# Conditioning weight groups and the application of scale and shift around the input products of a decoder step

## What was changed

Four weight groups (shift and scale of the first half) are multiplied ahead of the input products, two before and two after the row transposes; the other eight go one by one after the four `u` blocks and the first four `q` blocks. Row tiles are transposed after normalisation alone. Scale and shift rows are transposed on TensorE into `modT` (channels on partitions) and applied to `hT` per partition: by VectorE for four of the eight channel blocks of the prompt, by ScalarE for the other four, by GpSimd for the sample tokens. The round trip through `mods` for these two rows is gone. The bias tables move behind the first `u` block. Groups 4 to 11 all use slot 3; `x` is loaded ahead of group 1 and the first group of `w_in` right behind group 3. The remaining conditioning rows are kept in strips of nine partitions (`adaS`), and their biases and gains are loaded on GpSimd's queue.

```diff
@@ -65,26 +65,26 @@
         fills.append((key, who, bank))
 
     fill(("cT",), "D")
-    for g in range(4):
-        fill(("ada", g), "D")
-    for n in range(3):
-        fill(("gtab", n), "D")
-    for n in range(7):
-        fill(("stab", n), "A")
-    for g in range(4, 8):
+    for g in range(2):
         fill(("ada", g), "D")
     for t in range(TILES):
         for h in range(2):
             fill(("hT", t, h), "AD"[h])
-        if t < 4:
-            fill(("ada", 8 + t), "D")
-    fill(("state",), "D")
-    for c in range(4):
+    for g in range(2, 4):
+        fill(("ada", g), "D")
+    fill(("modT",), "D")
+    for n in range(10):
+        c = n % 4 if n < 4 else n - 4
         for h in range(2):
-            fill(("u", c, h), "AD"[h])
-    for c in range(6):
-        for h in range(2):
-            fill(("q", c, h), "AD"[h])
+            fill(("u" if n < 4 else "q", c, h), "AD"[h])
+        if n == 0:
+            fill(("state",), "D")
+            for m in range(3):
+                fill(("gtab", m), "D")
+            for m in range(7):
+                fill(("stab", m), "A")
+        if n < 8:
+            fill(("ada", 4 + n), "D")
     for g in (0, 1, 2):
         for t in range(TILES):
             fill(("k", g, t), "AD"[t % 2])
@@ -268,8 +268,9 @@
 
 
 def loads():
-    out = [(("ada", g), g % 4) for g in range(12)]
-    out += [(("in", g), g % 4) for g in range(6)] + [(("in", 6), 3)]
+    out = [(("ada", g), g) for g in range(4)] + [(("in", g), g) for g in range(3)]
+    out += [(("ada", g), 3) for g in range(4, 12)]
+    out += [(("in", 3), 3), (("in", 4), 0), (("in", 5), 1), (("in", 6), 3)]
     caches = [("c0", 0), ("c1", 0), ("c1", 1)] + [("c2", q) for q in range(4)]
     out += [(("K",) + key, n) for key, n in zip(caches, (0, 1, 2, 0, 1, 2, 0))]
...
@@ -746,46 +749,27 @@
-            load(("ada", 1))
             sp.dma_start(xall[:, 0:PT_, :], x_prompt[0].rearrange("(t p) d -> p t d", p=P)).then_inc(x_in, 16)
             sp.dma_start(xall[0:NS, PT_, :], x_sample.rearrange("b t d -> (b t) d")).then_inc(x_in, 16)
+            load(("ada", 1))
+            sp.dma_start(ada01[0:9, :], b_ada[:, 0:2 * D].broadcast_to([9, 2 * D])).then_inc(badd_in, 16)
+            sp.dma_start(gain0[0:9, :], g_pre_mix.broadcast_to([9, D])).then_inc(badd_in, 16)
             load(("ada", 2))
             load(("ada", 3))
+            load(("in", 0))
             sp.dma_start(oh_top[0:BINS, :], onehot_top).then_inc(onehots_in, 16)
             sp.dma_start(oh_smp[0:BINS, :], onehot_smp).then_inc(onehots_in, 16)
             sp.dma_start(relT[0:32, :], rel_bias).then_inc(onehots_in, 16)
...
-            for g in range(4, 7):
-                load(("ada", g))
-
-            sp.wait_ge(mods_rows, 1)
-            sp.dma_start(mods[:, 0:2, :], ada[0:9, 0:2 * D].rearrange("p (a b) -> p a b", b=D)).then_inc(mods_out, 16)
-            sp.wait_ge(mods_out, 16)
+            sp.dma_start(staterow[0:NB * PSTATE, :], state_pool[0].rearrange("b t c -> (b t) c")).then_inc(state_in, 16)
+            load(("in", 1))
+            load(("ada", 4))
+            load(("in", 2))
+            sp.dma_start(pscale[:], pool_scale[0].rearrange("(m p) -> p m", p=P), allow_slow_non_contiguous=True
...
-            spread(modb, (1, 0), modb_in)
-            for g in range(7, 12):
-                load(("ada", g))
-            sp.dma_start(staterow[0:NB * PSTATE, :], state_pool[0].rearrange("b t c -> (b t) c")).then_inc(state_in, 16)
-            for g in range(4):
-                load(("in", g))
@@ -795,10 +779,15 @@
             for n, h0, h1 in ((0, 0, 4), (1, 4, 8), (2, 8, 12), (0, 12, 20)):
                 sp.dma_start(sbias[h0:h1].rearrange("h t k -> h (t k)"),
                              stab[h0:h1, n * NT * NK:(n + 1) * NT * NK]).then_inc(tables_out, 16)
-            sp.wait_ge(mods_rows, 2)
-            sp.dma_start(mods[:, 2:6, :], ada[0:9, 2 * D:6 * D].rearrange("p (a b) -> p a b", b=D)).then_inc(mods_out, 16)
-            for g in range(4, 7):
+            for g in range(5, 12):
+                load(("ada", g))
+            for g in range(3, 7):
                 load(("in", g))
+                if g == 4:
+                    sp.wait_ge(mods_rows, 2)
+                    for j in range(4):
+                        sp.dma_start(mods[:, 2:6, :].rearrange("r q (a j c) -> j r (q a) c", a=2, j=4)[j],
+                                     adaS[32 * j:32 * j + 9]).then_inc(mods_out, 16)
 
             sp.wait_ge(tables_out, 16 * 8)
@@ -991,14 +980,27 @@
                 pool.wait_ge(pool_step, steps[0])
 
 
-            for t in range(TILES):
-                n = parts(t)
-                s = t // PT_
-                pool.wait_ge(hA_ready, t + 1)
-                if t == 0:
-                    pool.wait_ge(modb_in, 16 * 4)
-                pool.tensor_tensor(hbuf[0:n, t % 2, :], hbuf[0:n, t % 2, :], modb[0:n, 2 + s, :],
-                                   ALU.add).then_inc(h_ready, 1)
+            for j in range(4):
...
+            wait_emptied(pool, ("hT", PT_, 0))
+            wait_emptied(pool, ("hT", PT_, 1))
+            wait_emptied(pool, ("modT",))
+            new = hT[:, :, SEQ:TOK].rearrange("p k (b t) -> p k b t", b=NB)
+            link(pool.tensor_tensor(new, new, modT[:, 1, :, 1:9].unsqueeze(3).broadcast_to([P, KD, NB, NT]), ALU.mult))
+            pool.tensor_tensor(new, new, modT[:, 0, :, 1:9].unsqueeze(3).broadcast_to([P, KD, NB, NT]),
+                               ALU.add).then_inc(ht_pool, 1)
@@ -1194,35 +1195,36 @@
             act.activation(stat[:, 0, :], stat[:, 0, :], ACT.Sqrt).then_inc(root_ready, 1)
-            for n in range(7):
-                w = min(480, 3 * NT * NK - 480 * n)
-                empty(("stab", n), stab[0:20, 480 * n:480 * n + w], lambda b: b[0:20, 0:w])
-
-
             act.wait_ge(rn_ready, 1)
             for t in range(TILES + 1):
                 if t < TILES:
                     r = parts(t)
-                    if t >= 2:
-                        wait_fill(act, ("hT", t - 2, 1))
-                    act.activation(hbuf[0:r, t % 2, :], xall[0:r, t, :], ACT.Copy,
+                    act.activation(xall[0:r, t, :], xall[0:r, t, :], ACT.Copy,
                                    scale=stat[0:r, 0, t:t + 1]).then_inc(xn_ready, 1)
                 if t >= 1:
                     u = t - 1
                     r = parts(u)
                     empty(("hT", u, 0), hT[:, 0:4, toks(u)],
                           lambda b: b[:, 0:4 * r].rearrange("p (k n) -> p k n", k=4))
-
-            act.wait_ge(mods_rows, 2)
+            wait_emptied(act, ("modT",))
+            wait_emptied(act, ("hT", PT_, 1))
+            for k in range(4, KD):
+                v = hT[:, k, 0:SEQ]
+                ins = act.activation(v, v, ACT.Identity, scale=modT[:, 1, k, 0:1], bias=modT[:, 0, k, 0:1])
+            ins.then_inc(ht_act, 1)
             for c in range(4):
                 empty(("u", c, 0), uext[:, c, 16:304], lambda b: b[:, 0:288])
+                if c == 0:
+                    for n in range(7):
+                        w = min(480, 3 * NT * NK - 480 * n)
+                        empty(("stab", n), stab[0:20, 480 * n:480 * n + w], lambda b: b[0:20, 0:w])
             for c in range(6):
...
@@ -1508,24 +1510,25 @@
             def ada_group(g):
                 bank = wait_fill(dve, ("ada", g))
                 for j in range(4):
-                    v = ada[0:9, 512 * g + P * j:512 * g + P * (j + 1)]
-                    ins = dve.tensor_tensor(v, bank[32 * j:32 * j + 9, 0:P], v, ALU.add)
+                    strip = slice(32 * j, 32 * j + 9)
+                    v = ada01[0:9, 512 * g + P * j:512 * g + P * (j + 1)] if g < 4 else adaS[strip, g - 4, :]
+                    ins = dve.tensor_tensor(v, bank[strip, 0:P], v, ALU.add)
                 ins.then_inc(emptied["D"], 1)
 
-            def ada_row(q, gain, plus, mark):
-
-                v = ada[0:9, q * D:(q + 1) * D]
+            def ada_row(q, gain, plus):
+
                 wait_emptied(dve, ("ada", 2 * q + 1))
-                ins = dve.scalar_tensor_tensor(v, v, plus, gains[0:9, gain * D:(gain + 1) * D], ALU.add, ALU.mult)
-                if mark:
-                    ins.then_inc(mods_rows, 1)
+                for j in range(4):
+                    strip = slice(32 * j, 32 * j + 9)
+                    v = adaS[strip, 2 * q - 4:2 * q - 2, :]
+                    ins = dve.scalar_tensor_tensor(v, v, plus, gainS[strip, gain, :].rearrange("p (a c) -> p a c", a=2),
+                                                   ALU.add, ALU.mult)
+                return ins
 
             def norm_root(st, sums, roots):
@@ -1535,52 +1538,57 @@
...
-            for g in range(4):
-                ada_group(g)
-            ada_row(1, 0, 1.0, True)
+            ada_group(0)
             norm_root(stat[:, 0, :], TILES, 1)
-            for n in range(3):
-                empty(("gtab", n), gtab[0:20, n * GW:(n + 1) * GW], lambda b: b[0:20, 0:GW])
```

(231 more changed lines are left out.)

## The program it belongs to

```python
ada = jnp.einsum('bd,de->be', jax.nn.silu(c), w_ada) + b_ada
sh_m, sc_m, gt_m, sh_f, sc_f, gt_f = jnp.split(ada[:, None, :], 6, axis=-1)
m, new_state = mixer(rms_norm(x, g1) * (1 + sc_m) + sh_m)
x = x + gt_m * rms_norm(m, g2)
f = moe(rms_norm(x, g3) * (1 + sc_f) + sh_f, *moe_w)
x = x + gt_f * rms_norm(f, g4)
# the mixer begins with z = h @ w_in, split into pool channels, queries, keys, values and gates
```

## Baseline

| what | value |
|---|---|
| median of 3 runs | 1850.89 us (1842.18 to 1851.36) |
| profiled execution | 1849.39 us, its span 1847.6 us |
| TensorE (PE) busy | 1665.6 us, 90% of the span |
| VectorE / ScalarE / GpSimd busy | 488.9 / 340.4 / 269.7 us |
| chain that ended last, by engine | PE 81%, SP queue 7%, DMA 5%, VectorE 3% |
| mean granted TensorE clock | 0.948 |

### Its profile

One profiled execution on the slowest core, in us unless ns is written; L12 is line 12 of the kernel. 1 busy time (PEld: TensorE's weight loads), 2 busy tenths in 40 slices (PEclk: granted clock), 3 DMA queues, 4 the chain that ended last, 5 costly groups with the idle time before them and its releaser, 6 DMA issues.

```text
span 1847.6 us, 22748 instructions
## 1 busy us (share of the span) xinstructions
PE 1665.6 (90%) x7475; PEld 1038.8 (56%) x7476; DVE 488.9 (26%) x1001; ACT 340.4 (18%) x817; POOL 269.7 (15%) x511
## 2 busy tenths in 40 slices
PE   3599998998899899999979999999999999999920
PEld 2277886787677677745544444554444444444410
DVE  1330000257411111136841111111111111111149
ACT  2110000357330000014201111111111111111101
POOL 0120240032000000000011222222222222222200
PEclk7699999999899999999989999999999999999965
DMA  9972569432696952061155778876887788888466
GB/s 286 321 250 33 138 242 336 144 123 97 214 289 228 311 163 76 0 223 39 68 209 206 303 283 329 325 295 228 325 324 269 267 307 321 317 312 315 161 264 230
DMA packets 149263, 423.45 MB, mean 229 GB/s; under 512 B 20782, under 2 KB 86190, under 8 KB 121687
## 3 DMA queue, kind: packets, MB, share of 16 engines
q1 hardware_dynamic: 127091, 340.07, 51.9%
q0 software_dynamic: 22112, 82.54, 12.6%
HBM read 409.38 MB, written 94.60 MB: 273 GB/s over the span
## 4 chain that ended last, share of the span: by engine, by line
PE 81%; SPq 7%; DMA 5%; DVE 3%; issue 2%; POOL 1%; ACT 0%; POOLq 0%; DVEq 0%; ACTq 0%
PE bank L2025 74%; SPq L812 4%; PE bank L2563 3%; DMA arena<-yrows 1%; PE bank L2261 1%; DMA arena<-in_rel_bias 1%; PE bank L2580 1%; PE bank L2202 1%; DMA arena<-in_w_ada 1%; DMA arena<-in_cache_b 1%; SPq L718 1%; SPq L700 1%; SPq L727 1%; DMA arena<-in_w_in 0%; PE bank L2051 0%
## 5 line engine op out<-in xcount | busy, mean ns | idle before, releaser
L2025 PE MATMUL bank<-arena 128*128 (+11 forms) x6244 | 1543.6, 433 | 47.8 <-DMA arena<-in_w_ada 27.9
L2025 PEld LDWEIGHTS bank<-arena 128*128 128x128 f32 (+4 forms) x6244 | 890.0, 177 | 587.7 <-issue 451.7
L1963 DVE TENSOR_TENSOR arena<-bank,arena 128x256 f32<-128x256 f32 x70 | 29.7, 425 | 462.8 <-ACT arena L1440 462.8
L1180 ACT ACTIVATE arena<-bank 128x512 f32<-128x512 f32 (+6 forms) x147 | 72.5, 502 | 325.3 <-PE bank L2025 200.1
L1969 DVE TENSOR_SCALAR arena<-bank,wcol 128x512 f32<-128x512 f32 x70 | 52.5, 750 | 208.4 <-PE bank L2025 128.9
L1440 ACT ACTIVATE arena<-bank 128x256 f32<-128x256 f32 x70 | 26.9, 384 | 419.8 <-PE bank L2025 419.8
L2563 PEld LDWEIGHTS bank<-ident,arena 128*128 128x128 f32 x560 | 73.7, 191 | 44.0 <-issue 33.2
L1148 POOL DMA_INDIRECT yrows<-arena,scol x70 | 70.4, 1005 | 128.0 <-DVE arena L1969 81.9
L1451 ACT ACTIVATE arena<-bank,wcol 128x512 f32<-128x512 f32 x70 | 48.1, 687 | 214.3 <-PE bank L2025 132.6
L1500 DVE COPY arena<-bank 128x512 f32<-128x512 f32 (+6 forms) x59 | 34.6, 591 | 192.3 <-PE bank L2025 145.2
L2563 PE MATMUL bank<-ident,arena 128*128 128x128 f32 x560 | 74.6, 277 | 10.6 <-DMA arena<-h2rows,icol 10.6
(11 more groups left out here) (243 smaller groups left out, 703.2 us busy)
## 6 DMA issues: line engine op xcount, KB each, us to landing
arena<-in_we_gate SPq DMA_DIRECT2D x64, 1024.0 KB, 5.1
arena<-in_we_up SPq DMA_DIRECT2D x64, 1024.0 KB, 7.9
arena<-in_we_down SPq DMA_DIRECT2D x64, 1024.0 KB, 11.2
out<-in_cache_b POOLq DMA_DIRECT2D x8, 4080.0 KB, 16.7
arena<-in_w_ada SPq DMA_DIRECT2D x12, 2048.0 KB, 19.3
arena<-in_cache_b SPq DMA_DIRECT2D x96, 256.0 KB, 5.0
arena<-in_w_in SPq DMA_DIRECT2D x7, 2048.0 KB, 16.0
arena<-in_w_in SPq DMA_DIRECT2D x24, 512.0 KB, 7.1
```

What stands on the lines that cost most here:

```text
L1180: act.activation(out, pick(bank), ACT.Copy).then_inc(emptied["A"], 1)
L2025: return pe.matmul(out, lhsT, rhs, start=first, stop=last)
```

## Forecast, written ahead of the run

Up to 110 us the kernel was taken as bound by loads and waits, not TensorE. Summed terms end the `q` blocks near 169 us instead of 185, the rest moves up 16 us: 1835 us, between 1822 and 1849.

## Measured

The changed kernel takes 1922.74 us in the median (1914.66 to 1924.76, 4 runs) where the kernel before takes 1847.73 us: a ratio of 1.04, with a 95% interval of 1.0356 to 1.0445. It is slower by 75 us; the forecast was 1835 us.

What follows compares the result with a forecast made beforehand.

Steps and rivals of the forecast that it cites:

- 6 us of waits: Between first input block and end of the `q` blocks: 6 us of waits, mostly group 5's load queued behind the table writes.
- The first input block: Start of the input products: four groups, additions, scale row, transposes and application come first, so it starts near 54 us.
- The end of the ten `u` and `q` blocks: End of the input products for `u` and `q`: near 169 us instead of 185.
- the 185 us read for the kernel before: Where the prediction put the end of the `q` blocks in the kernel before the change.
- the other terms: After the first input block starts: ten blocks 75 us, eight groups 20, tables 10, a first block at low clock 4.
- the 75.4 us taken for ten blocks: Input products of the kernel before, from 109.92 us: ten blocks of `u` and `q` without a gap, 75.4 us.
- The idle 13.85 us: Before the first input block in the kernel before: TensorE idle 13.85 us in one piece before group 6.
- The prediction's one way to a slower kernel: Groups 5 to 11 sharing one slot: at 12 us per load, seven waits of 4 us, 1858 us; chance of slower 0.09.
- The work after that is bound by TensorE and moves up whole: Everything behind the `q` blocks: bound by TensorE, so it all comes 16 us earlier.

## Looking back

### Why the prediction was wrong

The main cause of the slower time is the place of the bias tables in the load queue. Four writes of the tables to device memory that take their data from 4 or 8 partitions, with four small ones behind them, keep SP in their issue for 104 us; the change puts them ahead of the load of weight group 5, and TensorE stands still for 100.28 us. With the four large writes taken from 128 partitions, at the same place in the queue and with only the small product and copies that this needs, the changed kernel took 1823.37 us, 1.5% less than the kernel before.

- The step that failed is one term of the sum: 6 us of waits, "mostly for group 5, whose load queues behind the table writes". The prediction saw the queue and gave the writes no size from the trace. They were there to be read before the change: in the kernel before, the four large writes alone held SP for 74.69 us, and 27 GB/s moved at a DMA share of 0.23 while they ran. They looked harmless there because TensorE had over 100 us of products whose loads had been issued before them. Measured in the changed kernel, the term is 105 us: 100.28 us for group 5 and 4.9 us for the groups behind it. With the wide writes all these waits are 7.7 us, so 6 us would have been near without the narrow ones.
- The first input block was forecast for 54 us and started at 51.19 us (109.92 us before). That term holds.
- The end of the ten `u` and `q` blocks was forecast for 169 us, 16 us ahead of the 185 us read for the kernel before. With the table writes moved behind the loads, the last of these blocks was emptied from 171.07 us on, against 189.48 us in the kernel before: a lead of 18.4 us, and the value products behind them kept it (281.3 against 299.7 us). So the other terms were together about right. The 185 us was a misreading: the 75.4 us taken for ten blocks were all the products in the stretch from 110 to 185 us, and the ten blocks take some 4 us more. It was luck that this does not count, since both kernels run the same blocks.
- The idle 13.85 us of the kernel before, put down to group 6, stood ahead of group 7, whose load stood behind the writing of the scale and shift rows to device memory and their reading back in SP's queue (issued at 65.17 us). No term of the sum used it.
- The prediction's one way to a slower kernel was that groups 5 to 11, sharing one slot, would each need 12 us to load. The single slot was kept in every run of the changed kernel, and except while the narrow writes lasted it cost at most 2.3 us a group. With the wide writes a load landed in 8.6 us in the median, a little more than the 7.9 us of the block that ran meanwhile (9.89 us less the 1.97 us of the group's own product, which must end before the next load may start).
- "The work after that is bound by TensorE and moves up whole" was not quite so: the kernel before waits 11.59 us ahead of the attention for biases that come through the same tables. With the wide writes in both kernels (1823.37 against 1836.32 us) neither waits for them there, and the change is worth 13 us, near the 16 us of the forecast.
- The books of the profiled executions close like this: 100.3 us of stall less the lead of 18.4 us leave the value products 81.9 us late (measured 380.59 against 299.73 us, 80.9); the wait for the biases, 11.6 us, falls away, which leaves the first weighted sums of the attention 70.9 us late; the end is 65.2 us late (1912.8 against 1847.6 us; the medians are 75 us apart). The last 5.7 us were not traced to a cause.
- Moving the writes does not repair it, since the transposed keys and the attention behind them wait for the tables. Behind the weight loads the writes cost 70.32 us ahead of the attention (1891.04 us in all); on GpSimd's queue beside the loads they delay groups 5 and 6 by 25.09 and 20.45 us (1867.07 us).

On why few partitions are slow: the writes from four partitions kept a share of 0.23 of the 16 DMA engines busy. The Trainium skill, DMA: Bandwidth & Descriptors, section "Why a DMA increments its semaphore by 16 and not by 1", says that a transfer is spread over the largest number of engines, at most 16, that divides the outermost dimension of both sides. For four heads that is 4 of 16, an estimate of 0.25, and for eight 0.5; the trace agrees, with shares of 0.23 and 0.45, and of 1.03 for the source of 128 partitions. The same page, section "Issuing engines are not separate DMA queues", says that a second issuing engine only saves issue time, usually small. The 25.09 us wait for group 5 beside writes on GpSimd's queue agrees with that, with the engines at a share of 0.99; the time in the issue was not small here, 104 us.

### What to carry to other kernels

Before a load is put behind another transfer in a queue, read that transfer's own time in the queue's timeline, even where it costs nothing now: a transfer that nobody waits for has no row among the waits. A low DMA share can mean a few engines at work for a long time and a queue that is held, not spare room. Lay a write of a broadcast out so that it starts from many partitions: from 128 instead of 4 or 8 it took 99 us off the changed kernel here (1922.74 to 1823.37 us).

### What the hardware showed that was not expected

- An issue is not always short: one `toep` write held SP for 29.92 us and the next for 28.78 us, and the four `sbias` writes behind them, 85 KB in all, for 35.88 us more. With the `toep` writes from 128 partitions these took 4.17 us and the unchanged `sbias` writes 2.93 us (12.48 and 7.31 us in the kernel before with the same edit).
- The narrow writes are slow beyond the number of engines: 30 GB/s at a share of 0.23, and 61 GB/s at 0.45 with the write from eight partitions, are 8 GB/s for each engine's worth of busy time, against 22 GB/s (367 GB/s at 1.03) with rows of the same 1536 bytes from 128 partitions. No run separates why.
- On GpSimd's queue the four narrow `toep` writes were issued in 4.33 us and landed in 36.3 us (the median of three) and 38.0 us, side by side, where they and the `sbias` writes held SP's queue for over 100 us.
